# Waits, banks and order of the input projections in a two-branch decoder layer

## The diff under test

The first chunk's latents are multiplied by rows of W (four pairs of 128 rows, all four groups in each pair as the piece lands) in place of by groups, and `w_lat` is packed and loaded so; VectorE writes their `Rw`, ScalarE only the squares. The 12 table steps go behind the second chunk's latent groups 1, 2 and 3, in banks 6, 7, 4 and 5. The constants are loaded later. A v row waits for the eviction of its own bank's last user, in a new order of banks `VT`; the row sums move behind v's third row. zb and u wait for single v rows, zb's first three evictions stand among v's last rows on ScalarE, the mixed chunks of a round stand between the zb tiles of the next, u has four buffers and the mix two, and VectorE's second operation on a chunk comes behind its first on the next chunk. In the first round the order is zb 0 to 2, u 0 to 2, zb 3, u 3. Left out below are waits that only follow these moves and bodies that move unchanged.

```diff
-        ub = [tmpf[:, (4 + i) * 512:(5 + i) * 512] for i in range(2)]
-        mt = tmpf[:, 3072:3584]
...
+        ub = [tmpf[:, (4 + i) * 512:(5 + i) * 512] for i in range(2)] + vt[1:3]
+        mt = [tmpf[:, 3072:3584], vt[0]]
...
-        lat_in = [piece(w_lat[0], 1024, YB[:, 0:1024], 0)]
-        x_pieces(0)
-        lat_in += [piece(w_lat[g], 1024, YB[:, g * 1024:(g + 1) * 1024], 0) for g in range(1, 4)]
+        lat_in = []
+        for k in range(4):
+            lat_in.append(piece(w_lat[k], 1024, YB[:, k * 1024:(k + 1) * 1024], 0))
+            x_in[(0, k)] = piece(xTc[0, k], 1024, xTb[:, 2 * k:2 * k + 2, ts(0)], 512)
...
+        def kbank(tc, i):
+            return ((4, 5, 0, 1) if tc == 3 else (0, 1, 4, 5))[i]
+        VT = (4, 5, 7, 6, 2, 3)
+        V_DONE = {b: max(t for t in range(16) if VT[t % 6] == b) + 1 for b in VT}
+        TBANK = (6, 7, 4, 5)
+        QBANK, VBANK = (0, 1, 2, 3, 7, 6), (2, 3, 7, 6)
...
-                if i == kpe_in:
+                if i == x_in[(2, 3)] - 1:
                     e.dma_start(out=cst, in_=consts).then_inc(d_cst, 16)
...
+            def tables(first, last):
                 w.wait_ge(d_col, 16)
                 w.wait_ge(a_sin, 2)
-                w.wait_ge(a_lat, 8)
-                for k in range(12):
-                    blk = k % 4
-                    rows = slice(32 * blk, 32 * blk + 32)
+                for k in range(first, last):
+                    rows = slice(32 * (k % 4), 32 * (k % 4) + 32)
+                    b = TBANK[k % 4]
                     if k >= 4:
                         w.wait_ge(v_tab if k % 2 else a_tab, (k - 4) // 2 + 1)
+                    elif k >= 2:
+                        w.wait_ge(a_r, 2)
                     if k < 8:
...
+            def first_latents():
+                for k in range(4):
+                    w.wait_ge(g_cast, x_in[(0, k)])
+                    for g in range(4):
+                        for dk in (2 * k, 2 * k + 1):
+                            i = e.matmul(ps[:, g, :], lhsT=wL[:, dk, g * 128:(g + 1) * 128], rhs=xTb[:, dk, ts(0)],
+                                         start=dk == 0, stop=dk == 7)
+                        if k == 3:
+                            i.then_inc(p_lat, 1)
             def latents(tc):
                 for g in range(4):
-                    w.wait_ge(g_cast, lat_in[g])
                     if tc == 1:
-                        w.wait_ge(a_tab, 6)
-                        w.wait_ge(v_tab, 6)
-                    elif tc >= 2 and g < 2:
+                        w.wait_ge(a_lat, 4)
+                        w.wait_ge(v_rw, g + 1)
+                    elif g < 2:
                         w.wait_ge(a_k, 4 * (tc - 2) + g + 1)
                         w.wait_ge(v_k, 4 * (tc - 2) + g + 1)
-                    elif tc >= 2:
+                    else:
                         w.wait_ge(v_vv if g == 3 else a_vv, 2 * (tc - 2) + 1)
-                    project(wL[:, g], tc, ps[:, g, :]).then_inc(p_lat, 1)
+                    project(wL[:, :, g * 128:(g + 1) * 128], tc, ps[:, g, :]).then_inc(p_lat, 1)
+                    if tc == 1 and g >= 1:
+                        tables(*((0, 2), (2, 6), (6, 12))[g - 1])
...
-            latents(0)
+            first_latents()
             sums(0)
-            tables()
+            latents(1)
+            w.wait_ge(a_tab, 5)
             rope_key(0)
-            for tc in range(1, NT):
+            sums(1)
+            rope_key(1)
+            queries(0)
+            expand(0)
+            for tc in range(2, NT):
                 latents(tc)
                 rope_key(tc)
...
-            w.wait_ge(a_k, 16)
-            w.wait_ge(v_k, 16)
-            w.wait_ge(v_qx, 16)
-            w.wait_ge(g_const, 8)
...
             w.wait_ge(g_cast, v_in)
-            w.wait_ge(a_qn, 24)
-            w.wait_ge(v_qn, 8)
-            w.wait_ge(a_vv, 8)
-            w.wait_ge(v_vv, 8)
             for t in range(16):
-                w.wait_ge(v_v1, t - 5)
+                b = VT[t % 6]
+                if t < 2:
+                    w.wait_ge(a_k, 12 + t + 1)
+                    w.wait_ge(v_k, 12 + t + 1)
+                elif t == 2:
+                    w.wait_ge(a_vv, 8)
+                elif t == 3:
+                    w.wait_ge(v_vv, 8)
+                else:
+                    w.wait_ge(v_v1, t - 5)
                 for dk in range(8):
-                    i = e.matmul(ps[:, 2 + t % 6, :], lhsT=xTb[:, dk, t * 128:(t + 1) * 128], rhs=wV[:, dk, :],
+                    i = e.matmul(ps[:, b, :], lhsT=xTb[:, dk, t * 128:(t + 1) * 128], rhs=wV[:, dk, :],
                                  start=dk == 0, stop=dk == 7)
                 i.then_inc(p_v, 1)
+                if t == 2:
+                    w.wait_ge(a_k, 16)
+                    w.wait_ge(v_k, 16)
+                    w.wait_ge(g_const, 8)
+                    for b in range(2):
+                        e.matmul(ps[:, b, :], lhsT=onesb[:, :], rhs=wsb[:, b * 512:(b + 1) * 512], start=True,
+                                 stop=True).then_inc(p_b2, 1)
+            def mixed(p, tc):
+                w.wait_ge(a_nv, 16)
+                w.wait_ge(v_v1, 16)
+                w.wait_ge(v_mix, 4 * p + tc - 1)
+                for k in range(4):
+                    for half in range(2):
+                        g = 2 * p + half
+                        i = e.matmul(ps[64 * half:64 * half + 64, 6 + tc % 2, k * 128:(k + 1) * 128],
+                                     lhsT=vn[:, 4 * tc + k, g * 64:(g + 1) * 64], rhs=wsb[:, g * 128:(g + 1) * 128],
+                                     start=True, stop=True)
+                i.then_inc(p_mix, 1)
             w.wait_ge(v_b2, 8)
-            w.wait_ge(v_v1, 16)
             for p in range(4):
...
+                for what, tc in (("zb", 0), ("zb", 1), ("zb", 2), ("u", 0), ("u", 1), ("u", 2), ("zb", 3), ("u", 3)) if p == 0 else (
+                        ("zb", 0), ("zb", 1), ("zb", 2), ("zb", 3), ("u", 0), ("u", 1), ("u", 2), ("u", 3)):
                     n = 4 * p + tc
-                    w.wait_ge(a_zb, n - 2)
-                    project(ring(2 * p), tc, ps[:, n % 3, :]).then_inc(p_zb, 1)
-                w.wait_ge(g_cast, g_in[2 * p + 1])
-                for tc in range(NT):
-                    n = 4 * p + tc
-                    w.wait_ge(a_u, n - 2)
-                    project(ring(2 * p + 1), tc, ps[:, 3 + n % 3, :]).then_inc(p_u, 1)
-                w.wait_ge(a_nv, 16)
-                for tc in range(NT):
-                    w.wait_ge(v_mix, 4 * p + tc - 1)
-                    for k in range(4):
-                        for half in range(2):
-                            g = 2 * p + half
-                            i = e.matmul(ps[64 * half:64 * half + 64, 6 + tc % 2, k * 128:(k + 1) * 128],
-                                         lhsT=vn[:, 4 * tc + k, g * 64:(g + 1) * 64], rhs=wsb[:, g * 128:(g + 1) * 128],
-                                         start=True, stop=True)
-                    i.then_inc(p_mix, 1)
+                    if what == "zb":
+                        if p:
+                            mixed(p - 1, tc)
+                        if n == 2:
+                            w.wait_ge(v_v1, V_DONE[2])
+                        w.wait_ge(a_zb, n - 2)
+                        project(ring(2 * p), tc, ps[:, n % 3, :]).then_inc(p_zb, 1)
+                    else:
+                        if n < 3:
+                            w.wait_ge(v_v1, V_DONE[3 + n])
+                        w.wait_ge(a_u, n - 2)
+                        project(ring(2 * p + 1), tc, ps[:, 3 + n % 3, :]).then_inc(p_u, 1)
+            for tc in range(NT):
+                mixed(3, tc)
...
+                    if tc == 1 and g >= 1:
+                        for k in ((2,), (4, 6), (8, 10))[g - 1]:
+                            spread_out(k)
...
+            for g in (3, 0, 1, 2):
+                w.wait_ge(p_lat, g + 1)
+                e.activation(out=SQ[:, g, :], in_=ps[:, g, :], func=AF.Square, bias=bm[:, g:g + 1], scale=1.0).then_inc(a_lat, 1)
             for k in range(2):
                 w.wait_ge(v_rope, (9, 17)[k])
                 e.activation(out=ang[1 + k], in_=ang[1 + k], func=AF.Sin, scale=0.999999).then_inc(a_sin, 1)
             norms(0)
-            for k in range(0, 12, 2):
-                spread_out(k)
             for tc in range(1, NT):
+                if tc == 1:
+                    spread_out(0)
                 latent_out(tc)
...
+            def zb_out(n):
+                p, tc = divmod(n, NT)
+                w.wait_ge(p_zb, n + 1)
+                w.wait_ge(g_uz, n - 3)
+                e.activation(out=zb[tc], in_=ps[:, n % 3, :], func=AF.Silu, bias=bm[:, 12 + p:13 + p],
+                             scale=1.0).then_inc(a_zb, 1)
...
+                if s_ >= 16:
+                    zb_out(s_ - 16)
             for p in range(4):
                 for tc in range(NT):
-                    n = 4 * p + tc
```

(155 more changed lines are left out.)

3 lines of the change are left out of this document (1 added, 2 removed).

## What the kernel has to compute

```python
h = x @ w_in + b_in     # columns: q latent 384, kv latent 128, rope key 32, z_a 512, u 512, v 512, z_b 512, g_a 1024, g_b 1024
# branch A: causal latent attention, 8 heads
q = rms_norm(c_q, g_q) @ w_uq                 # 64 plain and 32 rotary dimensions a head
k, v = rms_norm(c_kv, g_kv) @ w_ukv           # 64 plain dimensions of k a head, 64 of v
rotate the 32 dimensions of q and the shared rope key by cos and sin of positions * inv_freq
o = softmax(causal(q @ k.T) * 96**-0.5) @ v
y_a = o * silu(z_a)
# branch B: gating inside chunks of 128 tokens, 8 groups of 64 columns
v = layer_norm(gelu(v));  mixed = tril(w_s) @ v + b_s
y_b = gelu(u) * mixed * silu(z_b)
merged = sigmoid(g_a) * (y_a @ w_oa) + sigmoid(g_b) * (y_b @ w_ob)
out = layer_norm(2**0.25 * x + merged @ w_out)
```

## Baseline

| | |
|---|---|
| median of three runs | 740.45 us |
| the profiled execution | 739.02 us, span of its slowest core 737.2 us |
| spans of the 8 cores | 732.6 to 737.2 us |
| mean granted TensorE clock of the cores | 0.968 to 0.978 |
| busy, of the span | TensorE 641.8 us (87%), VectorE 434.4 (59%), ScalarE 381.3 (52%), GpSimd 237.9 (32%) |
| chain that ended last, by engine | TensorE 68%, VectorE 11%, issue 8%, ScalarE 6%, DMA 4% |

### One profiled run, no edit

How to read it: one execution, slowest core, us unless ns; L and a number is a source line. 1 busy time by engine, 2 the same in 40 slices (tenths; PEclk the granted TensorE clock), 3 DMA queues, 4 the chain that set the end, 5 groups by cost and what they waited for, 6 DMA issues and landing times.

```text
span 737.2 us, 11335 instructions; the slowest of 8 cores (732.6 to 737.2 us)
## 1 busy us (share of the span) xinstructions
PE 641.8 (87%) x3150; PEld 288.9 (39%) x3210; DVE 434.4 (59%) x668; ACT 381.3 (52%) x662; POOL 237.9 (32%) x245
## 2 busy tenths in 40 slices
PE   2899979788886988899999999879999999999990
PEld 0333333334433544444443343324444444444440
DVE  4656777724445559889898888702222222226997
ACT  0636774664442348888777888883222222222332
POOL 3573233524342104221111111003444434342433
PEclk9999998989997989999999999999999999999996
DMA  8972134302220200010000000000644344403533
GB/s 243 306 226 86 28 102 113 104 1 59 67 76 29 57 2 1 2 59 1 1 1 1 1 1 1 1 2 1 199 172 171 126 136 148 142 22 98 188 144 142
DMA packets 26636, 60.14 MB, mean 82 GB/s; under 512 B 3152, under 2 KB 14928, under 8 KB 26448
## 3 DMA queue, kind: packets, MB, share of 16 engines
q1 hardware_dynamic: 26144, 58.96, 24.8%
q10 hardware_dynamic: 432, 0.45, 0.3%
HBM read 48.85 MB, written 8.39 MB: 78 GB/s over the span
## 4 chain that ended last, share of the span: by engine, by line
PE 68%; DVE 11%; issue 8%; ACT 6%; DMA 4%; POOL 1%; SPq 0%; DVEq 0%; ACTq 0%; POOLq 0%
PE ps L637 27%; PE ps L836 9%; PE ps L801 6%; PE ps L849 5%; PE ps L762 4%; PE ps L875 4%; PE ps L871 4%; ACT tmp L998 3%; DMA qT<-xTc 3%; PE ps L887 2%; DVE xTb L1250 2%; DVE xTb L1235 2%; PE ps L712 2%; DMA qT<-w_lat 2%; PE ps L651 1%
## 5 line engine op out<-in xcount | busy, mean ns | idle before, releaser
L637 PE MATMUL ps<-xTb,wbf 128*128 128x512 bf16 x874 | 204.2, 384 | 15.6 <-DVE ZA L1153 7.6
L998 ACT ACTIVATE tmp<-ps 128x512 bf16<-128x512 f32 (+1 forms) x320 | 158.9, 531 | 41.0 <-PE ps L836 18.5
L637 PEld LDWEIGHTS ps<-xTb,wbf 128*128 128x128 bf16 x896 | 87.6, 99 | 119.7 <-issue 19.9
L836 PE MATMUL ps<-qT,kT 97*128 97x512 bf16 (+1 forms) x320 | 109.8, 348 | 21.5 <-ACT tmp L998 16.8
L1197 DVE TENSOR_REDUCE mx<-ps 128x2 f32<-128x1024 f32 x96 | 113.5, 1214 | 4.1 <-PE ps L801 2.0
L849 PE MATMUL ps<-tmp,Vp 128*128 128x512 bf16 (+3 forms) x299 | 96.5, 346 | 0.1
L1221 DVE SCALAR_TENSOR_TENSOR Vp<-Vp,ps 128x512 f32<-128x512 f32 x32 | 22.0, 687 | 126.6 <-PE ps L875 126.6
L801 PE MATMUL ps<-kT,qT 96*128 96x512 bf16 (+2 forms) x320 | 90.1, 350 | 2.8 <-DVE mx L1197 2.0
L590 POOL TENSOR_TENSOR tmp<-tmp,ZA 128x512 f32<-128x512 f32 x16 | 20.2, 1265 | 192.3 <-ACT tmp L1007 192.3
L1201 DVE TENSOR_REDUCE mx<-ps 128x1 f32<-128x128 f32 (+3 forms) x128 | 56.6, 483 | 38.0 <-PE ps L804 37.5
L836 PEld LDWEIGHTS ps<-qT,kT 97*128 97x128 bf16 x320 | 30.9, 97 | 97.0 <-issue 85.5
(11 more groups left out here) (132 smaller groups left out, 861.7 us busy)
## 6 DMA issues: line engine op xcount, KB each, us to landing
wst<-w_g SPq DMA_DIRECT2D x36, 512.0 KB, 4.7
out<-xTb SPq DMA_DIRECT2D x15, 512.0 KB, 2.6
wst<-w_o SPq DMA_DIRECT2D x8, 512.0 KB, 6.4
qT<-x SPq DMA_DIRECT2D x8, 512.0 KB, 5.1
wst<-xTc SPq DMA_DIRECT2D x6, 512.0 KB, 8.6
qT<-xTc SPq DMA_DIRECT2D x6, 512.0 KB, 10.3
kT<-xTc SPq DMA_DIRECT2D x4, 512.0 KB, 9.0
wst<-w_v SPq DMA_DIRECT2D x4, 512.0 KB, 5.4
```

What stands on the lines that cost most here:

```text
L637: i = e.matmul(dst, lhsT=lhsT[:, dk, :], rhs=xTb[:, dk, ts(tc)], start=dk == 0, stop=dk == 7)
L836: i = e.matmul(ps[:, slot % 2, c0:512], lhsT=kT[0:97, h, j * 128:(j + 1) * 128], rhs=qT[0:97, h, c * 512 + c0:(c + 1) * 512], start=True, ...
L998: e.activation(out=PT[slot % NP][:, c0:512], in_=ps[:, slot % 2, c0:512], func=AF.Exp, scale=QSCALE).then_inc(a_exp, 1)
```

## A guess before measuring

Up to the attention TensorE, 87% busy, was taken as the bound; 7.6 + 5 + 3 + 3 - 3 - 1.5, about 14, plus about 1, gave 15.5 us less: likeliest 725 us, 8 times in 10 between 716 and 733.

## On the chip

Change in run time: -1.4%.

The changed kernel takes 729.8 us (median of 4 runs) where the kernel before took 740.45: the ratio is 0.9855, 95% interval 0.9838 to 0.9871, or 10.7 us of 740.45. That is inside the forecast range, but two thirds of the 15.5 us that were forecast, and inside 2%.

The account below looks back on a forecast made before the run.

Parts of the forecast that it names:

- The step that failed: Between v's last row and zb's first tile: zb takes two banks v does not use, so the 7.6 us wait goes.
- The whole joint: Last expansion to first round: 7.6 us wait gone, about 3 saved ahead of v, about 3 added at u's fourth tile.
- That TensorE no longer restarts after a pause: Added to the sum beside attention and merge, which shift as they are: a gain of about 1 us.
- The 3 us that the joint was to save ahead of v: Between last expansion and v's first row, 4.3 us: a v row waiting for its own bank saves about 3.
- The added 3 us for u's fourth tile: First round: u's fourth tile waits for eviction of u's first, which ScalarE does after zb's fourth: about 3 us lost.
- The mix: Mixed chunks between zb tiles save about 5 of 6.2 us in the rounds; more buffers save 3 before za.
- The start: First 40 us: tables moved behind latents that need x; a loss of 1 to 2 us, 1.5 in the sum.
- That TensorE would idle for the second chunk's x: At the start, tables no longer fill the wait: TensorE idles for x and does the tables later.
- the 4 us that the prediction gave the constants moved behind it: At the start, moving 1.1 MB of constants back pays 4 us of TensorE's idling for x.
- The terms of the sum: The whole change: 7.6 + 5 + 3 + 3 - 3 - 1.5, about 14, plus about 1: 15.5 us less.

## Looking back

### Why the prediction came out as it did

Predicted were 15.5 us less, to 725 us; measured were 10.7 less, 729.8 us. The change has three parts: the start (order of the first chunk's latents, tables and loads), the joint (banks and waits from the last expansion over v's rows to the first round of zb and u) and the mix (mixed chunks between the next round's zb tiles, with more buffers). The main cause of what was gained is the mix: with it alone put back, the kernel took 739.5 us, ratio 0.9994, as slow as the kernel before. The main cause of what was missing is in v's rows: VectorE and ScalarE empty them at 2.22 us a row, slower than TensorE makes them (1.74), and the changed waits do not touch that.

- The step that failed: between v's last row and zb's first tile TensorE waits 7.6 us, and this was to go because zb takes free banks. The wait was the end of a queue. When TensorE was done with v, the last add was still 7 to 10 us away in both kernels, because ScalarE normalised a row only behind the next gelu and VectorE's next add waited for that. Finer waits let TensorE run six tiles ahead, and then it waited for the first zb eviction, which stands behind the same rows: 4.5 us, plus 2.9 for u's fourth tile. The whole joint was counted at 7.6 + 3 - 3 + 1 = 8.6 us; with it put back as before the kernel took 730.6 us, ratio 0.9867 against 0.9855, so it is worth 0.9 us, not told apart from nothing.
- The queue is shown and not only argued: with the normalisation moved ahead of the next gelu, and no other edit, the changed kernel went from 0.9855 to 0.9772 (722.7 us), its last adds came every 1.8 us and the 4.5 us wait vanished. The same edit in the kernel before cut the 7.6 us wait to 2.9 and the time to 736.2 us, ratio 0.9955.
- Two costs were not in the sum. The row sums, moved among v's rows, hold VectorE for 3 us at 117 to 120 us (read from the trace, not tried alone): v started 4.0 us earlier, but its last add came only 1.6 us earlier (148.08 against 149.67). And with one wait split in two, the tiles behind both ran at TensorE's lower clock (read from the traces): 3.57 us a tile against 1.83, 3.5 us for two tiles. The kernel before paid about 1.8 at its own restart (64 matmuls in 15.75 us, where the next rounds took about 14.0). That TensorE no longer restarts after a pause was counted as a gain of 1, for which no row was given; it is a loss of 1.5 to 2.
- The 3 us that the joint was to save ahead of v were taken from one piece of the chain that ended last, as 109.86 to 114.20 us. On TensorE itself the last expansion ends at 111.51 us (110.07 + 1.44), so 2.7 us lay there, and 1.0 of them were the matmuls of the row sums, which only moved. After the change v follows the expansion without a gap.
- The added 3 us for u's fourth tile came out: 2.9 measured. But 1.28 us of it is a table load on ScalarE between zb's fourth eviction and u's first, which the prediction does not name.
- The mix was counted at 5 us in the rounds and 3 at the joint to za, together 8. Measured on the slowest cores it is 4.4 and 2.1, by the medians over the cores 7.8 together; with the part put back 10.3 us by the ratios and 10.0 by the median spans over all runs. The mechanism was right, the size about right.
- The start was counted as a loss of 1.5 and is a gain of 2 to 3 us: with the old start the kernel took 732.0 us, ratio 0.9898. That TensorE would idle for the second chunk's x did not happen. After the change the second chunk's latents begin at 30.48 us straight behind the sums, and the first queries at 51.31 us instead of 54.22, as TensorE's timeline has it:

```profile
25.33 5.31 PE L660 MATMUL ps<-ZA,onesf 128*128 128x512 f32 x8 [2.21 <-ACT ZA L994]
30.48 3.62 PE L645 MATMUL ps<-xTb,YB 128*128 128x512 bf16 x15
...
51.31 3.83 PE L734 MATMUL ps<-tmp,YB 128*128 128x512 bf16 x17 [0.16 <-issue]
```

In the kernel before the tables had waits of their own, and the second chunk's latents ended in a wait for ScalarE:

```profile
32.61 1.74 PE L664 MATMUL ps<-tmp,col 32*128 32x512 f32 x8 [1.38 <-ACT ZA L901]
...
50.71 3.67 PE L651 MATMUL ps<-ZA,onesf 128*128 128x512 f32 x8 [1.34 <-ACT ZA L913]
54.22 4.05 PE L712 MATMUL ps<-tmp,YB 128*128 128x512 bf16 x17
```

After, latent groups and tables cover each other's evictions: TensorE has no wait over 0.2 us between 25.33 and 51.31 us. The profile gave a full DMA share for the first 40 us, and from it the prediction took x to be late; the share said nothing of which piece was in flight. GpSimd's casts say it: the last piece of the second chunk's x is cast at 35.15 us before, 5.5 us ahead of its first use, and at 31.64 after. That it comes 3.5 us earlier fits the 4 us that the prediction gave the constants moved behind it; that the constants do it was not tried alone.
- The terms of the sum add to 15.1 us, not 15.5. That the time still fell inside the range is in part luck: a joint that was counted about 8 us too high met a start that was counted about 4 us too low.
- Put back one at a time, the parts measure 10.3, 3.2 and 0.9 us by the ratios (mix, start, joint), and 10.0, 2.2 and 1.0 by the median spans over all runs, more than the 10.7 and 11.3 that they give together: the parts do not simply add. Each has an uncertainty of 1 to 2 us. That the mix is by far the largest is certain; the order of the other two and the single microseconds are not.

### What to carry to other kernels

A wait at a joint between two stages may be the end of a queue: before counting its removal as a gain, look how far the engine that ends it is behind when the stage's last result is ready, and what paces it row by row. In a ring of buffers between two engines, let the instruction that frees a buffer stand ahead of the one that waits for the other engine's newest result. And a short step that waits for another engine at every turn can be laid between longer work that does not: the mixed chunks between zb tiles wait 0.9 us where they waited 6.2.

### What the runs showed of the hardware

- In the changed kernel two waits of 4.45 and 2.93 us with one tile between them left TensorE at the lower level of its clock for the tiles behind both (granted clock 0.60 over 148.6 to 163.0 us, 3.57 us a tile), while with the normalisation moved ahead a single wait of 2.93 us left it at full clock (1.00, 1.89 us). The length of a wait alone does not decide it: in that second kernel a wait of 3.25 us kept the clock on core 1 and lost it on core 6, as TensorE's timelines of the two cores show:

```profile
150.95 1.89 PE L645 MATMUL ps<-xTb,wbf 128*128 128x512 bf16 x8 [3.25 <-ACT tmp L1038]
...
150.42 3.57 PE L645 MATMUL ps<-xTb,wbf 128*128 128x512 bf16 x8 [3.25 <-ACT tmp L1038]
```

- A change from zb's function to u's on ScalarE costs 1.3 us here: in the changed kernel the table load starts at 157.42 us, 0.01 us behind the eviction before it, takes 1.28, and the first gelu starts at 158.72. The Trainium skill, "ScalarE: Activation LUTs", section on what a table load costs, gives about 1283 ns for the load, which the trace confirms, and about 1380 ns of drain beside it, which this trace does not show.
